# The eight feature rows of an expert's weights that one partition holds: neighbours instead of strided

### What is the reference?

```python
def hierarchical_moe(h, w_group, b_group, w_expert, b_expert, w_gate, w_up, w_down):
    ...   # h 512 x 1024; top group of 4, then the top 2 of its 8 experts: weights `combine` (512 x 32)
    for e in range(N_EXPERTS):                       # 32
        he = jax.nn.silu(t @ w_gate[e]) * (t @ w_up[e])         # 1024 x 512 each
        y = y + combine[:, e:e + 1] * (he @ w_down[e])          # 512 x 1024
...
h = rmsnorm(x, g_pre_mix) * (1.0 + sc1) + sh1
x = x + gt1 * rmsnorm(token_mixer(h, ...), g_post_mix)
h = rmsnorm(x, g_pre_ffn) * (1.0 + sc2) + sh2
x = x + gt2 * rmsnorm(hierarchical_moe(h, ...), g_post_ffn)
```

### What was edited?

The rows of w_gate, w_up and w_down are laid on partitions in blocks: partition p takes rows 8p to 8p+7 of gate and up, and rows 4p to 4p+3 of down, each block one piece of 16 KB in HBM. The router's weights are laid out in the same way (pieces of 1152 bytes instead of 144). So that chunk c of the contracted axis is features 8p+c, VectorE writes h2 with its features regrouped (written 128 elements apart, read in order); the transposes of x then take packed columns. So that strip q of he holds features 4p+q, the gate and up product reads every fourth column of the weights. Numbers of transfers, bytes, matmuls, waits and buffers stay as they are.

```diff
--- before.py
+++ after.py
@@ -919,7 +919,7 @@
 
             sp.dma_start(k.view(W_OUT_NA, FC, D), k.dram["w_out"][HW:2 * HW].rearrange("(c p) n -> p c n", p=P)
                          ).then_inc(k.s_w_out[1], 16)
-            sp.dma_start(k.view(M_WAB, KC, NG + NE), k.dram["w_route"].rearrange("(c p) n -> p c n", p=P)
+            sp.dma_start(k.view(M_WAB, KC, NG + NE), k.dram["w_route"].rearrange("(p c) n -> p c n", p=P)
                          ).then_inc(k.s_w_route, 16)
 
             sp.wait_ge(s_vector, 4)
@@ -1338,12 +1338,7 @@
         name, rows = (("w_gate", KC), ("w_up", KC), ("w_down", DE // P))[i]
         src = k.dram[name][expert_at(position)]
         at = (GATE_UP_AT[place], GATE_UP_AT[place] + SLOT, DOWN_AT[place])[i]
-        if i == 2:
-            src = src.rearrange("(c p) n -> p c n", p=P)
-        else:
-            src = src.rearrange("(c p two) n -> p c (two n)", p=P, two=2)
-            rows //= 2
-        sp.dma_start(k.view(at, rows, SLOT // rows), src).then_inc(k.s_expert[place][i], 16)
+        sp.dma_start(k.view(at, rows, SLOT // rows), src.rearrange("(p c) n -> p c n", p=P)).then_inc(k.s_expert[place][i], 16)
 
 
 
@@ -1656,10 +1651,12 @@
                     dve.wait_ge(k.s_spread[1], 16)
                     dve.wait_ge(k.s_spread[2], 16)
                 dve.wait_ge(s_xroot, t + 1)
-                dve.scalar_tensor_tensor(h2[:, t, :], x1[:, t, :], rs[:, 1, t:t + 1], a2, ALU.mult,
-                                         ALU.mult).then_inc(s_h2, 1)
+
+                by_chunk = h2[:, t, :].rearrange("p (c q) -> p q c", q=P)
+                dve.scalar_tensor_tensor(by_chunk, x1[:, t, :].rearrange("p (q c) -> p q c", c=KC), rs[:, 1, t:t + 1],
+                                         a2.rearrange("p (q c) -> p q c", c=KC), ALU.mult, ALU.mult).then_inc(s_h2, 1)
                 dve.wait_ge(s_h2, 2 * t + 1)
-                dve.tensor_tensor(h2[:, t, :], h2[:, t, :], b2, ALU.add).then_inc(s_h2, 1)
+                dve.tensor_tensor(by_chunk, by_chunk, b2.rearrange("p (q c) -> p q c", c=KC), ALU.add).then_inc(s_h2, 1)
 
 
             dve.tensor_tensor(numbered, ident, k.const("slots")[:, 0:P], ALU.mult).then_inc(s_index, 1)
@@ -1862,7 +1859,7 @@
 
             def transpose_x():
                 for c in range(XQ // P):
-                    mm = pe.transpose(psXT[:, c * P:(c + 1) * P], x[:, c:XQ:2], ident)
+                    mm = pe.transpose(psXT[:, c * P:(c + 1) * P], x[:, c * P:(c + 1) * P], ident)
                 mm.then_inc(s_xT, 1)
 
             def tile(w, it, j):
@@ -1873,7 +1870,7 @@
                 for c in range(KC):
                     for q, strip in enumerate(quarters):
                         mm = pe.matmul(psGU[strip, 0:2 * HQ], xT[:, c % (XQ // P), c // (XQ // P), :],
-                                       gate_up[j][:, :, c, q * HQ:(q + 1) * HQ],
+                                       gate_up[j][:, :, c, q:DE:NQ],
                                        start=(c == 0), stop=(c == KC - 1))
                 mm.then_inc(s_gu, 1)
                 pe.wait_ge(s_sel, w + 2)
```

### What did one profiled run look like?

One profiled execution on the slowest core, in us unless ns is written; L12 is line 12 of the kernel. 1 busy time (PEld: TensorE's weight loads), 2 busy tenths in 40 slices (PEclk: granted clock), 3 DMA queues, 4 the chain that ended last, 5 costly groups with the idle time before them and its releaser, 6 DMA issues. The chain is left out here.

```text
span 1134.3 us, 31813 instructions
## 1 busy us (share of the span) xinstructions
PE 944.1 (83%) x13596; PEld 616.0 (54%) x13597; DVE 426.0 (38%) x796; ACT 274.2 (24%) x540; POOL 169.0 (15%) x145
## 2 busy tenths in 40 slices
PE   3599999958789999989965997699898768697755
PEld 1377777635588989975442643345454334354322
DVE  1589924887545564631543111111111101111114
ACT  2221121227512222230321222122222112121212
POOL 0333432250302040000000100000000000000012
PEclk9799999988899999998997998889998889899887
DMA  9735535100610000009156799999999999999955
GB/s 367 273 146 187 187 148 222 57 0 1 81 40 4 4 4 4 4 23 407 56 209 233 268 403 405 408 406 406 407 406 406 406 408 407 407 406 406 407 221 221
DMA packets 79106, 268.32 MB, mean 237 GB/s; under 512 B 13461, under 2 KB 13845, under 8 KB 75701
## 3 DMA queue, kind: packets, MB, share of 16 engines
q1 hardware_dynamic: 71264, 256.86, 58.9%
q0 software_dynamic: 7632, 10.17, 2.7%
q10 hardware_dynamic: 132, 0.13, 0.0%
HBM read 258.93 MB, written 8.14 MB: 235 GB/s over the span
## 5 line engine op out<-in xcount | busy, mean ns | idle before, releaser
L1875 PE MATMUL bank<-upper 128*32 128x256 f32 x2048 | 137.6, 428 | 61.3 <-DMA upper<-in_w_up 58.1
L404 PE MATMUL bank<-parts 128*128 128x512 f32 x672 | 160.1, 398 | 10.9 <-ACT upper L491 10.9
L404 PEld LDWEIGHTS bank<-parts 128*128 128x128 f32 x672 | 127.0, 190 | 44.8 <-ACT upper L491 11.2
L1875 PEld LDWEIGHTS bank<-upper 128*32 128x32 f32 x2048 | 74.5, 123 | 122.3 <-issue 84.9
L1858 PE MATMUL bank<-upper 128*32 128x256 f32 x1504 | 101.1, 387 | 5.8 <-DVE upper L1995 4.6
L1932 POOL DMA_DIRECT2D rows<-upper x45 | 31.3, 696 | 454.2 <-issue 257.8
L366 POOL TENSOR_TENSOR parts<-upper,parts 128x1024 fp32r<-128x1024 f32 x28 | 70.1, 2504 | 144.3 <-DVE parts L560 144.3
L1956 ACT ACTIVATE upper<-bank 128x128 f32<-128x128 f32 x46 | 12.8, 278 | 308.5 <-PE bank L1875 308.5
L985 PE MATMUL bank<-upper 64*64 64x64 f32 x2304 | 77.8, 219 | 3.5 <-ACT upper L1162 2.8
L1875 PE MATMUL bank<-lower,upper 128*32 128x256 f32 x896 | 59.1, 423 | 23.9 <-DMA lower<-in_w_up 18.6
L2006 DVE TENSOR_TENSOR upper<-upper,bank 128x128 f32<-128x128 f32 x46 | 13.2, 288 | 169.8 <-ACT upper L1956 169.8
(11 more groups left out here) (294 smaller groups left out, 1096.9 us busy)
## 6 DMA issues: line engine op xcount, KB each, us to landing
lower<-in_w_down SPq DMA_DIRECT2D x22, 2048.0 KB, 25.1
upper<-in_w_up SPq DMA_DIRECT2D x21, 2048.0 KB, 24.6
upper<-in_w_gate SPq DMA_DIRECT2D x21, 2048.0 KB, 23.8
upper<-in_w_ada SPq DMA_DIRECT2D x12, 2048.0 KB, 11.0
lower<-in_w_gate SPq DMA_DIRECT2D x11, 2048.0 KB, 24.3
lower<-in_w_up SPq DMA_DIRECT2D x11, 2048.0 KB, 24.9
upper<-in_w_down SPq DMA_DIRECT2D x10, 2048.0 KB, 24.7
upper<-in_w_in SPq DMA_DIRECT2D x7, 2048.0 KB, 11.5
```

Source lines behind the costliest of these rows:

```text
L404: mm = pe.matmul(out, left, right[:, c, :], start=(c == 0 and i == 0), stop=(c == KC - 1 and i == 2))
L1875: mm = pe.matmul(psGU[strip, 0:2 * HQ], xT[:, c % (XQ // P), c // (XQ // P), :], gate_up[j][:, :, c, q * HQ:(q + 1) * HQ], start=(c == 0), ...
```

### How fast was the old version?

| | |
|---|---|
| median time of the kernel | 1136.6 us |
| the profiled execution: time, span | 1135.89 us, 1134.3 us |
| TensorE busy in the span | 944.1 us (83%) |
| the hardware queue: packets, bytes, share of 16 engines | 71264, 256.86 MB, 58.9% |
| loads of w_gate, w_up, w_down to upper: median from issue to landing | 23.8, 24.6, 24.7 us |
| 650 to 1080 us, in stretches of 50 us (the last 30): transfer share, GB/s | 1.03 in each, 403 to 408 |
| 1090 to 1095 us, 1095 to 1100 us: transfer share | 0.53, 0.02 |

### What was expected?

It took the weight transfers to set the time from about 650 us to near 1092 us. 1136.6 - 19 (larger pieces) + 3 (VectorE on h2) gave about 1120 us, range 1110 to 1168.

### What happened to the run time?

Slower: a run takes 6.4% more time than it did.

The changed kernel takes 1204.43 us (median of 4 runs, 1203.04 to 1207.11), the kernel before 1132.72 us beside it: a ratio of 1.0636, with a 95% interval of 1.0578 to 1.0693. It is 6.4% slower. The profiled execution took 1203.04 us, its span is 1201.4 us.

A forecast was written before the change was run, and what follows sets the result against it.

The forecast's parts named there:

- the row stores: GpSimd's single stores, strongest way to be slower: 16 KB pieces lengthen landings, kernel near 1160 us; slower had chance 0.35.
- the step of four columns: Gate and up matmuls reading every fourth column: counted as nothing, since stepped transposes of x take 334 ns against 328.
- Transfers gain from 16 KB pieces: Expert weight transfers: 432 GB/s for 16 KB pieces, 5% over 411; 4.3% off 442 us, 19 us saved.
- 19 - 3 = 16: Terms of the sum: 19 us saved on weight transfers, 3 us added by VectorE's operations on h2 in routing.
- 101 - 67 = 34 us: Row stores: 2.3 us more for each of 44 asks for 101 us, against about 67 us of slack.
- VectorE's long step on h2: Two VectorE operations on h2 in routing: if a third longer, eight times 0.4 us, costing 3 us.

### Why was the prediction wrong?

It forecast 1120 us, faster, with slower at 0.35; the kernel went to 1204.43 us, beyond the top of its range. The chance for slower was meant for the row stores; the cause that decided was in none of its rivals.

- **Main cause: the step of four columns, taken as free.** The gate and up product now reads its weights 16 bytes apart. That alone, put on the kernel before with its 4 KB pieces, took it from 1130.59 to 1205.12 us; with the changed kernel's 16 KB pieces and packed columns it was 1153.39 us. A tile's 64 matmuls take 7.45 us instead of 3.45, so a tile takes 12.15 us of TensorE instead of 7.93, and 46 of them outlast the transfers. The expert stage had TensorE waiting some 77 us for weights, which looks like room; the gate and up products are busy 343.5 us instead of 196.7, and these 146.8 us fill it and leave 70. (Before, some products after a wait ran at half the clock; now the granted clock is 1.00 in every stretch from 650 to 1150 us, which gives a part back.)
- **The step of the argument that failed** was that the transposes of x, which read every second column, "take 334 ns against 328 for packed ones", and that nothing had to be counted for the gate and up matmuls. It carried a step of 8 bytes over to one of 16. Measured in those matmuls, 8 bytes cost 388 ns against 379, 16 bytes 632. And the row was no good control. The 328 ns belonged to another transpose, of another tensor; with packed columns the transposes of x themselves take 300 ns. Above all, the step shows in a transpose's weight load more than in its matmul. The weight loads of the same two groups before (540 to 700 us), and the transposes of x after (650 to 1090 us):

```profile
L1865 PEld LDWEIGHTS bank<-upper 128*128 128x128 f32 x22 | 3.5, 206 | 5.3 <-ACT upper L1962 4.1 <-ACT upper L1952 1.2
...
L1882 PEld LDWEIGHTS bank<-upper 128*128 128x128 f32 x10 | 1.4, 138 | 4.1 <-issue 4.1
```

```profile
L1862 PE MATMUL bank<-upper 128*128 128x128 f32 x72 | 15.8, 300 | 0.0
...
L1862 PEld LDWEIGHTS bank<-upper 128*128 128x128 f32 x72 | 7.2, 140 | 14.8 <-ACT upper L1959 14.8
```

206 ns with the step and 140 without: x is loaded as the weights of its transpose, where the gate and up matmuls stream the stepped operand. The Trainium skill, "SBUF — State Buffer", section "Door 1: The DMA port swizzle", says that accesses need at least two hits in a 16-byte line of the buffer to run at full rate: by that rule a step of two float32 is free and one of four is not. For the streamed operand the measured 388 and 632 ns agree, but for the few per cent of the step of two; the weight load with its 206 ns at a step of two does not. The same note says that four float32 is how far one can step for free; here the measurement decides, and it was not.

- **Transfers gain from 16 KB pieces: right, and nearly right in size.** The estimate was 432 GB/s for such pieces alone, against 411 for 4 KB, and 19 us saved. In the traces' packets a 4 KB piece takes 159 ns, an 8 KB piece 309 and a 16 KB piece 611 at the least, which is 429 GB/s. With the row stores in the mix it was 420 to 425 GB/s where it had been 403 to 408. With the step taken away and two stores in flight the kernel took 1118.64 us against 1131.93 us beside it, 13.3 us less (net of the slower VectorE operations), where the sum had 19 - 3 = 16. The Trainium skill, "DMA: Bandwidth & Descriptors", section "Where 436 GB/s comes from", puts the ceiling of the buffer's ports at 435 GB/s, and of the stretches of 50 us read here none came above 424. It also says that for transfers from HBM some 358 GB/s bind; the rates measured here, with one core at work, are above that.
- **Row stores: the named rival was real, and I weighed it too low.** GpSimd issues a store only when the one before has landed, and I feared that larger weight pieces would lengthen the landings. They went from 7.2 to 10.4 us (I had 2.3 us more in it), and with 16 KB pieces and packed columns the chain of single stores made 1153.39 us, where I had said near 1160 (its own terms, 101 - 67 = 34 us on top of 1120, give 1154). "Landings are so alike that I hold a delay independent of the piece for somewhat likelier" was wrong: with the step alone and 4 KB pieces they stay at 7.1 us, so the delay goes with the piece. In the changed kernel it costs nothing yet, since TensorE's tile is as long as the store's round, but undoing the step alone would not have brought the gain.
- **VectorE's long step on h2** cost more than the 0.4 us allowed for each operation: 1285 to 2008 ns and 1224 to 1922 ns, 5.7 us in eight operations. It did not show in the end: the first tile's products started at 608.0 us against 613.3 before, and between 606.0 and 612.3 us in the six kernels of the experiments, with and without it.

### What carries over to other kernels?

When a new layout is paid for with a step in what a matmul streams in, the size of the step decides: 8 bytes from one float32 column to the next cost 6% of the product's time (3.67 against 3.45 us), 16 bytes doubled it (7.45 us). A row at one step says nothing about another, and a row of an operand loaded as weights says nothing about a streamed one (there 8 bytes made a load of 140 ns one of 206). Where transfers are the limit, price the next limit too: here TensorE's tile (7.93 us) and the round of single stores (9.0 us) stood close behind the 10.6 us between tiles. Larger pieces in one queue slow the small transfers of another, so a store that must land before the next is issued should be looked at whenever the pieces beside it grow.

### What did the runs show that was not expected?

How a small store passes among large loads. In the kernel before, the store issued at 750.57 us; its packets, from 754.5 us on, by queue (packets, MB, share of 16 engines):

```profile
q1 hardware_dynamic: 225, 0.89, 88.6%
q0 software_dynamic: 140, 0.13, 15.1%
```

These are 140 of the store's 144 packets; the last ends at 757.4 us, 2.8 us after the first. In the kernel with 16 KB pieces and packed columns, issued at 751.17 us, from 755 us on:

```profile
q1 hardware_dynamic: 160, 2.36, 94.0%
q0 software_dynamic: 144, 0.13, 6.6%
```

That took 5.9 us. The first packet comes some 4 us after the issue in both. Then packets of the store and pieces of the loads take turns. A store has nine packets on each of the 16 engines: two of 4 KB, six of 16 bytes and one of 4. In the kernel with 16 KB pieces all 144 begin 3 to 4 ns before some load piece ends, and some piece begins 3 to 4 ns before each of them ends; at ten other distances at most 16 of 144 find one. So one piece passes after each packet of the store, and nine pieces of 611 ns or more make up most of the 5.9 us. With 4 KB pieces 139 and 138 of the 144 stand between pieces so, and more than one small piece can pass at a time (225 to 140 packets). The piece's size sets the landing. The Trainium skill, "DMA: Bandwidth & Descriptors", section "Queues, rings and completion order", says that an engine drains a whole packet of typically 9 to 17 descriptors before it turns to another ring. By that the nine of a store would pass together; here they passed one at a time. (The trace does not name the engine of a packet; the turns are read from the times.)

And the step's cost does not depend on the neighbours: a stepped product takes 2.04 times a packed one with four strips side by side and 2.06 times with one strip after the other (23.7 and 11.5 us a tile).
